# VectorE's expert search in a two-layer decoder: written out turn by turn, operands in PSUM, one lookup for both indices

### What does this kernel compute?

```python
qry = (x_c @ w_query).reshape(T, 8, 2, 128)
s1 = einsum('thd,nd->thn', qry[:, :, 0], sub_keys[0])    # 128 scores per token and head
s2 = einsum('thd,nd->thn', qry[:, :, 1], sub_keys[1])    # 128 more
v1, i1 = top_k(s1, 16); v2, i2 = top_k(s2, 16)
cand = v1[..., :, None] + v2[..., None, :]               # 16 x 16 sums
top_s, pos = top_k(cand, 16)
experts = take((i1[..., :, None] * 128 + i2[..., None, :]), pos)
g = softmax(top_s)
act = gelu(einsum('td,thkd->thk', x_c, expert_u[experts]))
y = einsum('thk,thkd->td', g * act, expert_v[experts])
```

### Which lines change?

- The hardware loop of VectorE over the pass is written out: 16 turns of 8 blocks follow one another in the code, with fixed addresses. TensorE, ACT, POOL and SP keep their loops.
- `fix` and its copy are gone; MAX8, FIND_INDEX8 and MATCH_REPLACE8 read `S`.
- Both halves of the scores are searched side by side, so that the one's instruction stands between the other's and its wait. The struck-out values go into two halves of `cut`. The search is cut into six parts, one behind each of the first six transposes of a turn.
- The first half's 16 values (`topv_ps`), the two places (`place_ps`) and the matrix of hits (`hits`, 2 x 16 x 16) lie in PSUM, in banks 6 and 7.
- The gate values are written by MAX8 straight into `routes`; the copy is gone.
- Both indices are looked up together: one comparison, one product, one sum over 512 elements in place of three over 256 elements for each. The integer indices are used as they are; the conversions to floats are gone.

```diff
+        topv_ps = ps[:, 7, 0:TOPK]
+        hits = ps[:, 6, :].rearrange("p (a k m) -> p a k m", a=2, k=TOPK)
+        place_ps = ps[:, 7, 3 * TOPK:5 * TOPK].bitcast(U32).rearrange("p (a k) -> p a k", a=2)
...
-                with dve.Fori(0, NKEYS // U_STEP) as it:
...
-                    turn(0)
-                    dve.wait_ge(*after("S_out", l, 8))
-                    R(V.tensor_copy(fix[:, :, :], S[:, bass.ds(it, 1), :, :].rearrange("p a h n -> p (a h) n")))
-                    top16(fix[:, 0, :], cut[:, 0:NKEYS], topv[:, 0, :], topi[:, 0, :])
-                    turn(1)
-                    top16(fix[:, 1, :], cut[:, 0:NKEYS], topv[:, 1, :], topi[:, 1, :])
...
+                def turn(n):
+                    b = n % RING
+                    dve.wait_ge(*after(f"u_in{b}", l, 64 * (n // RING + 1)))
+                    dve.wait_ge(*after("u_lo", l, n + 1))
+                    V.transpose(uT[b][:, :], ring[b][:, :]).then_inc(s("u_turned"), 1)
...
+                    val_0, val_1, val_2 = topv_ps, topv[:, 1, :], routes[:, 2, TOPK * n:TOPK * n + TOPK]
+                    src_0, src_1 = S[:, n, 0, :], S[:, n, 1, :]
+                    cut_0, cut_1 = cut[:, 0:NKEYS], cut[:, NKEYS:2 * NKEYS]
...
+                    def first_eights():
+                        top_0 = did(V.max(val_0[:, 0:8], src_0))
+                        top_1 = did(V.max(val_1[:, 0:8], src_1))
+                        wait_route(top_0)
+                        did(V.max_index(topi[:, 0, 0:8], val_0[:, 0:8], src_0))
+                        rest_0 = did(V.match_replace(cut_0, val_0[:, 0:8], src_0, -3e38))
+                        wait_route(top_1)
+                        did(V.max_index(topi[:, 1, 0:8], val_1[:, 0:8], src_1))
+                        rest_1 = did(V.match_replace(cut_1, val_1[:, 0:8], src_1, -3e38))
+                        wait_route(rest_0)
...
+                    def sums():
+                        wait_route(did(V.tensor_tensor(cand[:, :, :], spread(val_0, 2, TOPK), spread(val_1, 1, TOPK),
+                                                       ALU.add)))
...
+                    def places():
+                        did(V.tensor_scalar(place_ps[:, 0, :], topi[:, 2, :], 4, None, ALU.logical_shift_right))
+                        wait_route(did(V.tensor_scalar(place_ps[:, 1, :], topi[:, 2, :], 15, None, ALU.bitwise_and)))
+                        wait_route(did(V.tensor_tensor(hits, spread(place_ps, 3, TOPK),
+                                                       spread(spread(iota[:, 0:TOPK], 1, TOPK), 1, 2), ALU.is_equal)))
+
+                    def names():
+                        wait_route(did(V.tensor_tensor(hits, hits, spread(topi[:, 0:2, :], 2, TOPK),
+                                                       ALU.mult)))
+                        wait_route(did(V.tensor_reduce(routes[:, 0:2, TOPK * n:TOPK * n + TOPK], hits,
+                                                       AX, ALU.add)))
...
+                for it in range(NKEYS // U_STEP):
+                    parts = route_parts(it)
+                    for b in range(U_STEP):
+                        turn(it * U_STEP + b)
+                        if it == 0 and b == 0:
+                            dve.wait_ge(*after("S_out", l, 8))
+                        if b < len(parts):
+                            parts[b]()
```

More of the change, by code:

```diff
@@ L315, in v_at @@
             return (4 if q < 2 else 5, HD * (4 * (q % 2) + i))
[L317 to L323, removed]
         @block.sync
@@ L690, in _, with did, wait_route @@
             L = lambda ins: link(dve, "dve", ins)
+            route_steps = [0]
+            def did(ins):
+                route_steps[0] += 1
+                ins.then_inc(s("route_step"), 1)
+                return route_steps[0]
+            def wait_route(step):
+                dve.wait_ge(s("route_step"), step)
             for l in range(LAYERS):
@@ L914, in _ @@
                 dve.wait_ge(*after("x_kept", l, 32))
-                with dve.Fori(0, NKEYS // U_STEP) as it:
[L916 to L936, removed]
-                    turn(0)
-                    dve.wait_ge(*after("S_out", l, 8))
-                    R(V.tensor_copy(fix[:, :, :], S[:, bass.ds(it, 1), :, :].rearrange("p a h n -> p (a h) n")))
-                    top16(fix[:, 0, :], cut[:, 0:NKEYS], topv[:, 0, :], topi[:, 0, :])
-                    turn(1)
-                    top16(fix[:, 1, :], cut[:, 0:NKEYS], topv[:, 1, :], topi[:, 1, :])
-                    turn(2)
-                    R(V.tensor_tensor(cand[:, :, :], spread(topv[:, 0, :], 2, TOPK), spread(topv[:, 1, :], 1, TOPK),
-                                      ALU.add))
-                    flat = cand[:, :, :].rearrange("p a b -> p (a b)")
[L949 to L957, removed]
-                    R(V.tensor_copy(topf[:, 2, :], topb[:, :]))
-                    pick(R, 1, routes[:, 1, bass.ds(it * TOPK, TOPK)])
-                    turn(5)
-                    R(V.tensor_copy(routes[:, 2, bass.ds(it * TOPK, TOPK)], topv[:, 2, :]))
-                    turn(6)
-                    turn(7)
-                    dve.sem_clear(rs)
@@ new lines, in turn, with route_parts, second_eights, sums_rest @@
+                def turn(n):
[3 more added lines that the diff above has]
+                    V.transpose(uT[b][:, :], ring[b][:, :]).then_inc(s("u_turned"), 1)
+                def route_parts(n):
+                    val_0, val_1, val_2 = topv_ps, topv[:, 1, :], routes[:, 2, TOPK * n:TOPK * n + TOPK]
+                    src_0, src_1 = S[:, n, 0, :], S[:, n, 1, :]
+                    cut_0, cut_1 = cut[:, 0:NKEYS], cut[:, NKEYS:2 * NKEYS]
+                    flat = cand[:, :, :].rearrange("p a b -> p (a b)")
+                    def first_eights():
[8 more added lines that the diff above has]
+                        wait_route(rest_0)
+                    def second_eights():
+                        top_0 = did(V.max(val_0[:, 8:16], cut_0))
+                        wait_route(top_0 - 1)
+                        top_1 = did(V.max(val_1[:, 8:16], cut_1))
+                        wait_route(top_0)
+                        did(V.max_index(topi[:, 0, 8:16], val_0[:, 8:16], cut_0))
+                        wait_route(top_1)
+                        did(V.max_index(topi[:, 1, 8:16], val_1[:, 8:16], cut_1))
+                    def sums():
+                        wait_route(did(V.tensor_tensor(cand[:, :, :], spread(val_0, 2, TOPK), spread(val_1, 1, TOPK),
+                                                       ALU.add)))
+                        wait_route(did(V.max(val_2[:, 0:8], flat)))
+                        did(V.max_index(topi[:, 2, 0:8], val_2[:, 0:8], flat))
+                    def sums_rest():
+                        wait_route(did(V.match_replace(cut[:, :], val_2[:, 0:8], flat, -3e38)))
+                        wait_route(did(V.max(val_2[:, 8:16], cut[:, :])))
+                        wait_route(did(V.max_index(topi[:, 2, 8:16], val_2[:, 8:16], cut[:, :])))
+                    def places():
[8 more added lines that the diff above has]
+                                                       AX, ALU.add)))
+                    return first_eights, second_eights, sums, sums_rest, places, names
```

2 lines of the change are left out of this document (removed).

### What does the profiler show before the change?

The page is one execution under the profiler, slowest core; times in us unless marked ns, Lnnn a source line. Parts: engine busy times, 40 slices in busy tenths (PEclk is TensorE's granted clock), DMA queues, the critical chain, the costliest instruction groups (busy, mean ns, idle before and its releaser), DMA issues. The chain is left out here.

```text
span 2441.4 us, 42170 instructions
## 1 busy us (share of the span) xinstructions
PE 2078.4 (85%) x12468; PEld 1817.9 (74%) x12468; DVE 1820.4 (75%) x2680; ACT 1151.3 (47%) x1878; POOL 952.3 (39%) x536
## 2 busy tenths in 40 slices
PE   3757889999996689999997668888888867999998
PEld 2743889999985577877865448888888855788886
DVE  5882389999989965777759335999999799555555
ACT  2341354554547644544543323544454575545453
POOL 1600167777768700000046011776777676000000
PEclk8868899999998899999999689999999988999999
DMA  9439146566650046888751361665556400556564
GB/s 361 153 106 234 44 124 169 155 164 170 160 151 1 0 141 216 288 302 311 281 205 42 84 144 44 160 159 152 148 154 162 122 0 0 172 191 196 190 196 165
DMA packets 220771, 379.37 MB, mean 155 GB/s; under 512 B 22839, under 2 KB 155703, under 8 KB 215353
## 3 DMA queue, kind: packets, MB, share of 16 engines
q1 hardware_dynamic: 220734, 378.89, 51.3%
HBM read 375.64 MB, written 3.15 MB: 155 GB/s over the span
## 5 line engine op out<-in xcount | busy, mean ns | idle before, releaser
L1316 POOL TENSOR_TENSOR lo<-uT,hi 128x1024 fp32r<-128x1024 f32 x256 | 617.1, 2425 | 337.6 <-ACT hi L1218 314.3
L1035 DVE TENSOR_TENSOR lo<-ring,hi 128x1024 fp32r<-128x1024 f32 x256 | 313.5, 1225 | 240.4 <-PE ps L678 237.2
L1218 ACT ACTIVATE hi<-uT 128x1024 fp32r<-128x1024 f32 x256 | 269.3, 1057 | 231.2 <-DVE uT L919 226.0
L646 PE MATMUL ps<-hT_hi,hi 128*128 128x256 f32 x2048 | 300.8, 291 | 66.3 <-ACT hi L1218 65.9
L919 DVE STREAM_TRANSPOSE uT<-ring 128x1024 f32<-128x1024 f32 x256 | 311.4, 1235 | 26.6 <-DVE routes L323 6.8
L646 PEld LDWEIGHTS ps<-hT_hi,hi 128*128 128x128 f32 x2048 | 270.7, 197 | 76.6 <-ACT hi L1218 76.0
L646 PE MATMUL ps<-hT_hi,lo 128*128 128x256 f32 x2048 | 294.2, 286 | 12.7 <-POOL lo L1316 12.6
L1290 ACT ACTIVATE hi<-ring 128x1024 fp32r<-128x1024 f32 x256 | 268.7, 1050 | 57.7 <-DMA ring<-in_peer_v 57.4
L646 PE MATMUL ps<-hT_lo,hi 128*128 128x256 f32 x2048 | 293.3, 287 | 0.0
L678 PE MATMUL ps<-hi,w_hi 128*128 128x512 f32 x1024 | 277.8, 394 | 13.1 <-DVE lo L1035 13.1
L646 PEld LDWEIGHTS ps<-hT_hi,lo 128*128 128x128 f32 x2048 | 264.0, 192 | 21.9 <-POOL lo L1316 21.5
(11 more groups left out here) (208 smaller groups left out, 2680.3 us busy)
## 6 DMA issues: line engine op xcount, KB each, us to landing
ring<-in_peer_u SPq DMA_DIRECT2D x1024, 128.0 KB, 2.9
ring<-in_peer_v SPq DMA_DIRECT2D x256, 512.0 KB, 3.5
ada<-in_ada_w SPq DMA_DIRECT2D x12, 2048.0 KB, 9.5
ada<-in_ada_w SPq DMA_DIRECT2D x24, 1024.0 KB, 7.4
wq<-in_peer_wq SPq DMA_DIRECT2D x8, 2048.0 KB, 27.7
w_in<-in_w_in_cd SPq DMA_DIRECT2D x6, 2048.0 KB, 12.2
w_in<-in_w_in_ab SPq DMA_DIRECT2D x4, 2048.0 KB, 18.9
w_out<-in_w_out_ab SPq DMA_DIRECT2D x1, 4096.0 KB, 13.0
```

Of the source, the lines that this page charges most:

```text
L646: last = mm(dst, w[:, P * k:P * k + P], m[:, k, :], start=n == 0, stop=n == 3 * KC - 1)
L1035: V.tensor_tensor(lo[b % 2][:, :], ring[b][:, :], hi[b][:, :], ALU.subtract).then_inc(s("v_lo"), 1)
L1218: A(hi[b % 4][:, :].rearrange("p (c g i) -> p c g i", c=KC, g=4), uT[b % 4][:, :].rearrange("p (g c i) -> p c g i", g=4, c=KC), ACT.Copy). ...
L1316: nc.gpsimd.tensor_tensor(lo[b % 2][:, :].rearrange("p (c g i) -> p c g i", c=KC, g=4), uT[b % 4][:, :].rearrange("p (g c i) -> p c g i", ...
```

### What were the times without the change?

| | |
|---|---|
| median of 3 runs | 2448.19 us (2440.79 to 2449.9) |
| span of the profiled execution, first to last instruction | 2441.4 us |
| granted TensorE clock, mean over the span | 0.935 |
| busy share: TensorE / its weight loads / VectorE / ACT / POOL | 85 / 74 / 75 / 47 / 39 % |
| mean DMA rate | 155 GB/s |

### What did the forecast say?

VectorE was taken to bound the first pass; with TensorE setting the pace, 368.6 + 4.5 = 373.1 us a layer saves 44.2 + 65.9 = 110.1 us, so the span falls from 2441.4 to 2331.3 and the median to 2338 us, range 2324 to 2366.

### Did it help?

Change in run time: -4.6%.

The kernel after takes 2333.4 us (median of 4 runs, 2332.3 to 2334.33), the one before 2446.07 us (4 runs beside them, 2440.79 to 2449.9): a ratio of 0.9542 (0.9524 to 0.9559). That is 4.6 us under the forecast of 2338 and inside its range. The profiled span fell from 2441.4 to 2330.4 us, by 111.0; the granted clock is 0.939, it was 0.935.

What follows compares the result with a forecast made beforehand.

Steps and rivals of the forecast that it cites:

- TensorE's pace: First pass: 2.88 us per block of 24 matmuls, 23.04 us a turn, 368.6 us a layer; chance 0.69.
- The start cost: Start of the first pass: TensorE loses 4.5 us a layer, taken between 0 and 7.2.
- the step from the span to the median: The profiled span lies 6.8 us below the runs' median, so a span of 2331.3 us becomes 2338 us.
- the first eights: VectorE's longest search part between two transposes, first pass: 2.1 us, or 2.2 with gaps.
- VectorE's new turn: First pass: 18.5 us of work, divided by 93% to 19.9 us a turn, at the upper bound 21.8.
- the sign of being right: In the pass's stretches TensorE busy throughout, VectorE for some 18 to 19 us of 23.
- The unit prices: VectorE's instruction durations taken from profile rows, such as 425 ns over 256 elements and 686 ns over 512.
- The gain by layer: First pass: 44.2 us gained in layer 0 and 65.9 us in layer 1, together 110.1 us.
- The waits: VectorE's search waits for POOL at L322, L946 and L957: 3.3 us a turn in layer 0, all to go.
- The wait stays: Rival: PSUM operands don't free VectorE from POOL, turns of 23.2 and 24.5 us, 2365 us; chance 0.12.
- TensorE does not flow without a break: Rival: TensorE loses 1 us in each of the first passes' 32 turns, 2370 us; chance 0.14.
- Starved of instructions: Rival: VectorE's written-out search, 1406 rows for 588, lacks instructions; 2550 us at 10 us a turn; chance 0.03.

Runs made afterwards that it cites:

- the 20 MAX8 above: The kernel after with twenty more MAX8 over 256 values per turn on VectorE, five behind each odd block: 2425.53 us, ratio 0.9931.
- the kernel with 8 MAX8: The kernel after with its PSUM operands back in SBUF and eight more MAX8 over 256 values per turn on VectorE: 2385.07 us, ratio 0.9763.
- the kernel with SBUF operands: The kernel after with the first half's values, the places and the hit matrix back in SBUF: 2330.44 us, ratio 0.9548.
- the written-out kernel with two MAX8: The kernel before with VectorE's loop written out and two more MAX8 over 256 values at each turn's end: 2472.0 us, ratio 1.0117.

### Why was the prediction right?

**What bounds the kernel.** Held: it was VectorE, at a TensorE share of 85% on the page. Every kernel with all of TensorE's work in which VectorE's turn came under 23.04 us shows TensorE busy for 50.00 of 50 us and takes 2328 to 2335 us.

**TensorE's pace.** Held to the hundredth: turns of 23.04 us in all kernels that reach it, and blocks of 2.88.

**The start cost.** I took 4.5 us a layer, it was 2.4. That made the passes 4.2 us too long together, but it is not the reason for the error of 4.6 us. The span was forecast at 2331.3 us and is 2330.4: the 4.2 us were nearly made up by the 5.0 us between the passes, less the earlier start of 1.7, and that is luck. The other 3.8 us of the error are the step from the span to the median. I added the 6.8 us of the kernel before; after the change the median is only 3.0 us above the span.

The 4.5 us were a choice between 0 and 7.2 and not a sum. What TensorE lost is in its timeline, kernel after, layer 0:

```profile
315.87 1.23 PE L639 MATMUL ps<-hT_hi,hi 128*128 128x256 f32 x8 [1.10 <-ACT hi L1238]
...
318.33 1.22 PE L639 MATMUL ps<-hT_hi,lo 128*128 128x256 f32 x8 [0.29 <-POOL lo L1336]
```

It waited 1.10 us for the second block's `hi` and 0.29 for its `lo`; the rest of the 2.4 us is in the first groups of eight matmuls, several of which start 1.05 us apart instead of 0.96. One part of my estimate can be checked alone: I priced the first eights at 2.1 us, and they take 0.5 us less. Here they run from 418.70 to 420.26, 1.56 us. The timeline of VectorE, kernel after:

```profile
418.70 0.26 DVE L933 MAX8 ps<-S 128x8 f32<-128x128 f32 x1
418.87 0.27 DVE L934 MAX8 topv<-S 128x8 f32<-128x128 f32 x1
419.06 0.08 DVE L936 MATCH_VALUE_LOAD topi<-ps,S 128x8 f32 x1
419.13 0.28 DVE L936 FIND_INDEX8 topi<-ps,S 128x8 uint32<-128x128 f32 x1
419.33 0.08 DVE L937 MATCH_VALUE_LOAD cut<-ps,S 128x8 f32 x1
...
420.26 1.25 DVE L923 STREAM_TRANSPOSE uT<-ring 128x1024 f32<-128x1024 f32 x1
```

The second MAX8 starts 0.17 us behind the first, which lasts 0.26. An instruction that does not wait for its predecessor's result starts before that one has ended, so a sum of durations counts the overlap twice.

**VectorE's new turn.** I priced 18.5 us of work and divided by 0.93 for gaps: 19.9. It is 16.7 to 16.8 us. One number is direct: in the first turn of layer 0, in which nothing waits, the comparison L966 starts at 322.02 and in the next turn at 338.70, 16.68 us later. The other comes from the 20 MAX8 above. VectorE is busy for 35.93 of 50 us at 600 to 650, 16.6 us a turn, where I had named 18 to 19 as the sign of being right. Two steps failed. The 7% of gaps belonged to the old code, in which nearly each instruction waited for the one before and address rows stood between; they do not carry over to interleaved ones. And the sum counted overlaps. The unit prices were good: for the passes over 512 elements, with `hits` in PSUM, I took 686 ns of bounds 425 and 1300, and they are 668 to 700; the sums took 386 where I took 425. Since the turn is hidden behind TensorE, the error of 3 us cost the forecast nothing; it made me miss the expectation for 20 MAX8 instead.

**The gain by layer.** 44.2 and 65.9 us were forecast, 46.3 and 68.0 measured.

**The waits.** I took 3.3 us a turn as the price of the waits in layer 0; they are 5.3. I left out the conversion L952 (959 ns for 140), the copy `fix` (1182 for 250) and the copy of the gates (317 for 132). What I called a shift at L957 is the mask, the shift is L953; both handle 16 elements, and the price holds. I called the 1.3 us by which layer 1's turn is longer a further wait without asking why; the steady turns differ by 1.7 us, and the waits, 6.9 against 5.3, by as much. It did no harm here, since the forecast removed them all.

**The rivals.** *The wait stays*: refuted, one duration each, 386, 155 and 668 to 700 ns, in a stretch in which POOL is busy for 20.55 of 25 us. By the rule quoted from the Trainium skill, "SBUF — State Buffer", section "Who interferes with whom", these waits had to go, and the trace agrees, in both directions: with the operands back in SBUF they are 1895 ns for 386. But I had tied the gain to this rule, and that tie was wrong: at 16.8 us of work the turn with the waits is 16.8 + 3.1 = 19.9 us, or 21.2 with the 4.4 us of the kernel with 8 MAX8, under 23.04 in any case, and the kernel with SBUF operands took 2330.44 us. My price for this rival, 2365 us, came from the over-estimated turn. My argument against it was also wrong: the mask L957, the conversion L952 and the copy L940 read one operand and did wait. And the 1.8 and 2.5 us that I gave for the waits at L957 and L322 are whole durations; the waits in them are 1.6 and 2.1 us. *TensorE does not flow without a break*: refuted, 50.00 of 50 us at 600 to 650 with a granted clock of 1.00, and 27.00 of 27 us at 1530 to 1557 in layer 1. *Starved of instructions*: refuted. The smaller instruction queue moves 25 packets where it moved 15, and the kernel before with only its loop written out was faster, not slower (2391.24 us). By the rule quoted from "Runtime: NRT & Kernel Launch", section "Instruction fetch mechanics", of the Trainium skill, straight code is fetched ahead and the fetching stays hidden, and these runs agree: the kernel after takes 2333.4 us written out and 2332.66 with its search in the loop.

### What carries over to other kernels?

When two edits each take an engine off the path, they do not add up: find the turn of the next engine (here 23.04 us) and test each edit alone before crediting it, and measure the slack with dummy work rather than by adding durations. An engine's own turn can be read where it runs ahead with full buffers, as in the first turn here. And a wait of VectorE for POOL that shows as 1 to 2 us on one instruction is a matter of place: a small shift of the code can double it or swallow it, so that an experiment that moves instructions must be read by the length of its turns, layer by layer.

### What did the runs show that I had not expected?

- The same loop ran in two patterns within one launch, 25.6 us a turn in layer 0 and 27.27 in layer 1, before the change. Adding 0.92 us of work changed the second by 0.01 us and most turns of the first by 1.8 us; in the written-out loop it added 2.4 us to most turns.
- A mask of 16 elements took 2.08 us on average (L959 of the written-out kernel with two MAX8) for a work of 0.16, so the wait is the rest of POOL's instruction of 2.40 us and not a share of the waiting instruction's size.
- The three passes over 512 elements take 668 to 700 ns with `hits` in PSUM, within 8 ns of the comparison and the sum with SBUF operands alone (692 and 686 ns for 700 and 692, in the kernel with SBUF operands, where these two do not wait).
- Rows that work out addresses from a loop's register go with 0.83 us of idle time a turn of VectorE in the kernel before, though no row of the page shows them as busy.
